# Neighbourhood attention: both heads of a pair in one VectorE instruction each

## The edit

For neighbourhood attention alone, bias, mask, maximum, negated maximum and reciprocal are each one instruction over the two heads of a pair, whose scores stand in neighbouring PSUM banks. The normalisation stays one instruction for each head. The order on VectorE becomes: bias, mask, maximum and negation of pair d, then reciprocal and both normalisations of pair d - 1. The signal a_nm is raised by 2 at once. TensorE's and ScalarE's streams are as they were; window attention keeps its form.

```diff
--- before.py
+++ after.py
@@ -1078,18 +1078,42 @@
                             ins = dve.tensor_copy(q_rot[:, k % 2, :], src)
                         ins.then_inc(s_qd, 1)
 
+            def pair_bias(u, n, p):
+
+                at = 512 * (u % 4)
+                s = PSF[:, at:at + 1024].rearrange("p (h x) -> p h x", h=2)[:, :, 0:256].rearrange("p h (r c) -> p h r c", c=KC)
+                w0 = key_start(n) - n * QC + 16
+                step.done(dve.scalar_tensor_tensor(s, rpbT[:, bass.ds(p * 2, 2), :, w0:w0 + KC], 1.0 / SCALE, s, ALU.mult, ALU.add))
+                step.done(dve.tensor_tensor(s, s, na_mask[:, n, :].unsqueeze(1).unsqueeze(1).to_broadcast([P, 2, ROWS, KC]), ALU.add))
+
+            def neighbourhood(l, todo, p, ub):
+
+                for d in range(len(todo) // 2 + 1):
+                    if d < len(todo) // 2:
+                        u = 2 * d
+                        _, (what, _, n, s0) = todo[u]
+                        c = att[:, u % 8:u % 8 + 2, :]
+                        dve.wait_ge(a_s, ub + (u + 2))
+                        if what == "lat":
+                            pair_bias(u, n, p)
+                        s = PSF[:, 512 * (u % 4):512 * (u % 4) + 1024].rearrange("p (h x) -> p h x", h=2)
+                        step.done(dve.tensor_reduce(c[:, :, 0:1], s[:, :, s0 - 256:512], AX.X, ALU.max))
+                        dve.tensor_scalar(c[:, :, 1], c[:, :, 0], -SCALE, None, ALU.mult).then_inc(a_nm, 2)
+                    if d:
+                        u = 2 * d - 2
+                        c = att[:, u % 8:u % 8 + 2, :]
+                        dve.wait_ge(a_p, ub + (u + 2))
+                        step.done(dve.reciprocal(c[:, :, 0], c[:, :, 2]))
+                        for x in range(2):
+                            part = prob[:, x, todo[u][1][3] - P:640]
+                            dve.tensor_scalar(part, part, c[:, x, 0:1], None, ALU.mult).then_inc(a_n, 1)
+
             def softmax_bias(kind, todo, u, head):
 
                 _, (what, hh, n, s0) = todo[u]
                 lo, mid, _ = score_span(kind, u, s0)
                 if what == "ctx":
                     return 0
-                if kind == NA:
-                    s = PSF[:, lo:mid].rearrange("p (r c) -> p r c", c=KC)
-                    w0 = key_start(n) - n * QC + 16
-                    step.done(dve.scalar_tensor_tensor(s, rpbT[:, head, :, w0:w0 + KC], 1.0 / SCALE, s, ALU.mult, ALU.add))
-                    step.done(dve.tensor_tensor(s, s, na_mask[:, n, :].unsqueeze(1).to_broadcast([P, ROWS, KC]), ALU.add))
-                    return 2
                 if n == LT - 1:
                     s, mask = PSF[:, lo:lo + P], swa_mask[:, 0, :]
                 else:
@@ -1104,7 +1128,7 @@
                 U = len(todo)
                 lat = 2 * NCB
 
-                per = 2 * lat + 2 * U if kind == NA else 4 * NCB + 4 * U + 1
+                per = lat + U if kind == NA else 4 * NCB + 4 * U + 1
                 if kind == NA:
                     dve.wait_ge(s_rpb[l], 16)
                 else:
@@ -1112,9 +1136,11 @@
                 with step.loop(2 if kind == SWA else PAIRS, per) as g:
                     p = g * 2 if kind == SWA else g
                     ub = p * UN[l] + unit_base(l, kind)
-                    if kind == SWA:
+                    if kind == NA:
+                        neighbourhood(l, todo, p, ub)
+                    else:
                         step.done(dve.tensor_copy(sink_st[:], sinks[:, bass.ds(p * 2, 4)]))
-                    for u in range(U + 1):
+                    for u in range(0 if kind == NA else U + 1):
                         if u < U:
                             pp, (what, hh, n, s0) = todo[u]
                             lo, _, hi = score_span(kind, u, s0)
@@ -1122,18 +1148,14 @@
                             dve.wait_ge(a_s, ub + (u + 1))
                             softmax_bias(kind, todo, u, p * 2 + hh)
                             step.done(dve.tensor_reduce(c[:, 0:1], PSF[:, lo:hi], AX.X, ALU.max))
-                            if kind == SWA:
-                                step.done(dve.tensor_scalar(c[:, 0:1], c[:, 0:1], SCALE, sink_st[:, 2 * pp + hh:2 * pp + hh + 1], ALU.mult, ALU.max))
-                                dve.tensor_scalar(c[:, 1:2], c[:, 0:1], -1.0, None, ALU.mult).then_inc(a_nm, 1)
-                            else:
-                                dve.tensor_scalar(c[:, 1:2], c[:, 0:1], -SCALE, None, ALU.mult).then_inc(a_nm, 1)
+                            step.done(dve.tensor_scalar(c[:, 0:1], c[:, 0:1], SCALE, sink_st[:, 2 * pp + hh:2 * pp + hh + 1], ALU.mult, ALU.max))
+                            dve.tensor_scalar(c[:, 1:2], c[:, 0:1], -1.0, None, ALU.mult).then_inc(a_nm, 1)
                         w = u - 1
                         if 0 <= w < U:
 
                             c = att[:, w % 8, :]
                             dve.wait_ge(a_p, ub + (w + 1))
-                            if kind == SWA:
-                                step.done(dve.tensor_tensor(c[:, 2:3], c[:, 2:3], c[:, 3:4], ALU.add))
+                            step.done(dve.tensor_tensor(c[:, 2:3], c[:, 2:3], c[:, 3:4], ALU.add))
                             step.done(dve.reciprocal(c[:, 0:1], c[:, 2:3]))
                             part = prob[:, w % 2, todo[w][1][3] - P:640]
                             dve.tensor_scalar(part, part, c[:, 0:1], None, ALU.mult).then_inc(a_n, 1)
```

## The computation

```python
s_loc = jnp.einsum('brnqhd,brinjhd->bhrnqij', qg, kg).astype(jnp.float32) * scale + bias[None]
s_loc = jnp.where(col_ok[:, :, None, :], s_loc, -jnp.inf)
s_loc = s_loc.reshape(B, H, rows, ncb, NA_QC, kh * NA_KC)
s_ctx = jnp.einsum('brnqhd,bmhd->bhrnqm', qg, k_ctx).astype(jnp.float32) * scale
p = jax.nn.softmax(jnp.concatenate([s_loc, s_ctx], axis=-1), axis=-1).astype(v.dtype)
p_loc = p[..., :kh * NA_KC].reshape(B, H, rows, ncb, NA_QC, kh, NA_KC)
p_ctx = p[..., kh * NA_KC:]
o = jnp.einsum('bhrnqij,brinjhd->brnqhd', p_loc, vg) + jnp.einsum('bhrnqm,bmhd->brnqhd', p_ctx, v_ctx)
```

## The kernel as it stood

| | before |
|---|---|
| time, median of 3 runs (lowest to highest) | 5186.68 us (5166.71 to 5187.19) |
| the profiled execution's own time | 5169.83 us |
| its span in the profile | 5168.0 us |
| TensorE (PE) busy | 4333.9 us, 84% |
| VectorE (DVE) busy | 3305.1 us, 64% |
| ScalarE (ACT) busy | 1220.5 us, 24% |
| L1090, bias, 128x256, 64 times | 27.2 us, 425 ns each |
| L1124, maximum, 160 times | 415 / 691 / 826 ns (lowest, median, highest) |
| chain that ended last | PE 44%, DMA 30%, DVE 18%, ACT 4%, issue 3% |

### Profiler output for the unedited kernel

One profiled execution on the slowest core, in us unless ns is written; L12 is line 12 of the kernel. 1 busy time (PEld: TensorE's weight loads), 2 busy tenths in 40 slices (PEclk: granted clock), 3 DMA queues, 4 the chain that ended last, 5 costly groups with the idle time before them and its releaser, 6 DMA issues.

```text
span 5168.0 us, 40761 instructions
## 1 busy us (share of the span) xinstructions
PE 4333.9 (84%) x12169; PEld 2033.2 (39%) x12169; DVE 3305.1 (64%) x8003; ACT 1220.5 (24%) x3154; POOL 1470.0 (28%) x1365
## 2 busy tenths in 40 slices
PE   7989999878888888888787789789978888888876
PEld 3555555433333333333333235454433333333332
DVE  3256463367777777777787852551157777777786
ACT  1245100022222222222222211440012222222221
POOL 0000011024444444444444420000014444444443
PEclk8999999989999999999999989889989999999999
DMA  4110344269999999999999961112139999999998
GB/s 190 59 40 8 128 164 158 71 277 420 415 418 413 419 410 421 413 421 414 416 419 415 415 267 55 42 47 79 74 143 421 421 419 417 414 415 420 411 420 347
DMA packets 221562, 1516.54 MB, mean 293 GB/s; under 512 B 26026, under 2 KB 26794, under 8 KB 51906
## 3 DMA queue, kind: packets, MB, share of 16 engines
q0 software_dynamic: 195872, 1384.26, 65.3%
q1 hardware_dynamic: 25332, 130.09, 6.8%
q10 hardware_dynamic: 176, 0.08, 0.0%
HBM read 1509.01 MB, written 5.32 MB: 293 GB/s over the span
## 4 chain that ended last, share of the span: by engine, by line
PE 44%; DMA 30%; DVE 18%; ACT 4%; issue 3%; SPq 0%; POOL 0%; DVEq 0%; ACTq 0%; POOLq 0%
DMA arena<-in_peer_uv,expert_u 30%; PE PS L759 15%; PE PS L698 8%; DVE arena L1281 7%; PE PS L703 4%; PE PS L556 4%; PE PS L573 3%; PE PS L717 3%; PE PS L731 2%; PE PS L644 1%; PE PS L634 1%; ACT arena L965 1%; PE PS L598 1%; PE PS L678 1%; ACT arena L960 1%
## 5 line engine op out<-in xcount | busy, mean ns | idle before, releaser
L759 PE MATMUL PS<-arena 128*128 128x512 f32 x5120 | 2421.9, 619 | 631.8 <-ACT arena L965 630.0
L1359 POOL DMA_INDIRECT arena<-in_peer_uv,expert_u x1280 | 1426.9, 1115 | 2793.1 <-PE PS L759 1749.1
L1281 DVE CUSTOM_DVE_ANT_0 arena<-arena,H 128x1024 f32<-128x1024 f32 x1280 | 1545.3, 1224 | 424.4 <-DMA arena<-in_peer_uv,expert_u 411.7
L759 PEld LDWEIGHTS PS<-arena 128*128 128x128 f32 x5120 | 957.1, 195 | 2017.4 <-issue 1147.8
L960 ACT ACTIVATE arena<-arena 128x2 f32<-128x2 f32 x640 | 130.1, 203 | 2125.7 <-DVE arena L1281 2125.5
L965 ACT ACTIVATE arena<-ident,arena 128x128 f32<-128x128 f32 x1280 | 443.9, 394 | 147.7 <-DVE arena L1284 146.8
L731 PE MATMUL PS<-arena 128*128 128x512 f32 (+1 forms) x768 | 312.1, 524 | 1.4 <-ACT arena L808 1.4
L1350 POOL DMA_DIRECT2D modb<-in_ada_t x76 | 40.1, 528 | 802.1 <-DVEq L81 802.1
L1284 DVE TENSOR_TENSOR arena<-arena 128x2 f32<-128x2 f32 x640 | 104.1, 163 | 233.7 <-ACT arena L960 233.7
L731 PEld LDWEIGHTS PS<-arena 128*128 128x128 f32 x768 | 146.5, 191 | 179.1 <-issue 176.1
L698 PE MATMUL PS<-arena,H 128*128 128x512 f32 (+1 forms) x576 | 212.3, 525 | 1.9 <-ACT arena L910 1.9
(11 more groups left out here) (149 smaller groups left out, 3797.0 us busy)
## 6 DMA issues: line engine op xcount, KB each, us to landing
modb<-in_ada_t POOLq DMA_DIRECT2D x80, 512.0 KB, 4.3
arena<-in_peer_uv,expert_u POOLq DMA_INDIRECT x1280, 13.0
H<-in_wgb SPq DMA_DIRECT2D x8, 2304.0 KB, 8.5
arena<-in_wgb SPq DMA_DIRECT2D x8, 2304.0 KB, 8.5
arena<-in_wqs SPq DMA_DIRECT2D x32, 576.0 KB, 8.3
arena<-in_w_tok SPq DMA_DIRECT2D x4, 2048.0 KB, 13.7
arena<-in_wqk SPq DMA_DIRECT2D x8, 1024.0 KB, 4.8
arena<-in_w_out SPq DMA_DIRECT2D x8, 1024.0 KB, 6.7
```

Source lines behind the costliest of these rows:

```text
L759: mm = pe.matmul(PS[:, 2 * e + half, :], diag[:, c % DIAGS, :], UV[:, c % RING, D + half * 512:D + (half + 1) * 512], start=x == 0, stop=x ...
L1281: dve.tensor_tensor_reduce(row, row, H[:, k, :], 1.0, 0.0, ALU.mult, ALU.add, act_in[:, e, s:s + 1]).then_inc(u_dot, 1)
L1359: pool.indirect_dma_start(UV[:, c % RING, :], None, t["peer_uv"][l], bass.IndirectOffsetOnAxis(ap=expert_u[:, n % AHEAD, s:s + 1], axis=0) ...
```

## Expected

The prediction took VectorE to pace neighbourhood attention before, and a ring through TensorE and ScalarE after; 4 x 8 + 4 x 5 = 52 us of delay gave 5238 us, with 5208 to 5268 holding it 8 times in 10.

## Measured

Change in run time: +1.8%.

The changed kernel took 5271.38 us (median of 6 runs, 5262.7 to 5280.72) against 5178.18 us before (6 runs, 5166.4 to 5187.19): ratio 1.0182, 95% interval 1.0161 to 1.0202, so 93 us slower. The forecast was 5238 us, with 5208 to 5268.

What follows compares the result with a forecast made beforehand.

Steps and rivals of the forecast that it cites:

- What joining saves: Neighbourhood attention, VectorE: fixed costs drop, its work on a pair becomes about 4.1 us, alone saving 0.5 us a pair.
- The ring: Neighbourhood attention: normalisation, transposes, copy, scores, bias, mask, maximum take 6.8 us against 4.62, about 2.2 lost per following latent pair.
- some 8: Layer 0 neighbourhood attention: the next projections start some 8 us later in each of four passes.
- VectorE as setting the pace before: Neighbourhood attention before the change: VectorE starts units 2.31 us apart, 4.62 us a pair, all in the chain of waits.
- The step that failed: the clock: TensorE idles more in neighbourhood attention and already shows half speed in places, which could add a few microseconds.
- The sum: Neighbourhood attention: four layer 0 passes 8 us later, four layer 1 passes 5 us later, 52 us together.
- The rival named in advance: Only VectorE's busy time counts: three or four pairs in eight passes save 0.5 us, about 5170 us; no separate chance.

Runs made afterwards that it cites:

- both remedies: Changed kernel with scores of a pair computed one step earlier and 12 (layer 0) or 24 (layer 1) filler transposes in step 2 of each pass: 5196.37 us.

## Review

### Why the prediction was right in its direction and too small

**The main cause.** The change puts the normalisation of both heads of a pair behind bias, mask and maximum of the next pair. TensorE executes in order and transposes those probabilities before it computes the scores that VectorE needs next. That closes a ring, and the idling in it brought TensorE's granted clock down: one pair takes 8.0 to 8.6 us in the trace after, against 4.62 (two units of 2.31 us) before. With TensorE's scores moved ahead of the transposes and its idle stretch filled, and every wide instruction kept, the kernel took 5196 us in place of 5271, against 5178 before; with the new order and the narrow bias, mask and maximum, 5296. Order is the cause, width is not. Passes of layer 0 grew from 45.9 to 60.3 us, of layer 1 from 40.5 to 51.6, which sums to the whole difference of the profiles.

**What joining saves.** The forecast estimated 0.7 us for bias and mask over 512 columns and 1.25 for the maximum over 1,024, from the narrow forms. The trace has 0.70, 0.70 and 1.23 us. That part was right, and so was counting no gain from it where VectorE then waits for scores. The Trainium skill (Perfetto Trace Analysis, Optimizing Scalar/DVE Operations) says that grouping into larger operations can improve throughput if the engine is saturated, and that otherwise, where the engine causes bubbles on others, breaking instructions up may let work be completed sooner. In this case's traces VectorE was saturated in two pairs of a pass (8.65 us busy of 9.20), and yet grouping lost; after it, VectorE was busy for 3.74 us of 8.6. Nor did breaking bias, mask and maximum up again in the new order help: 5296 us, slower by 25. What decided here was what had stood between the instructions that were joined.

**The ring.** The forecast laid one turn of the ring, from one negated maximum to the next, out as 6.8 us. In the changed kernel with filler transposes, a turn at granted clock 1.00 took 6.8 us, each term within 0.1 us of the layout. In layer 0, where the fillers held the mean clock at 0.98, a pass was 8.6 us longer than before; the forecast had said some 8. The mechanism and this size were right for a TensorE at full speed. One reading was too wide: the forecast took VectorE as setting the pace before. That holds for the second pass of layer 0; in the first and third the chain already leaves VectorE after the first latent unit and goes through transposes and scores.

**The step that failed: the clock.** The forecast took all of TensorE's terms at full speed and said of half speed that it "could add a few microseconds". The sum gave 52 us and 93 were measured, so 41 us were missed. (In absolute time it was 33 us, as the three runs then at hand put the kernel before at 5186.68 us and six put it at 5178.18.) The mean granted clock over the neighbourhood passes fell from 0.97 to 0.79 in layer 0 and from 0.91 to 0.76 in layer 1, and TensorE took 31 and 21 us longer for the same matmuls, not all of it in the chain of waits. In the two turns read, the clock was 0.60 and 0.79. Eight transposes rose from 1.34 to as much as 2.13 us and eight score matmuls from 1.11 to 2.06, and both stand in the ring, so a turn took 8.0 to 8.6 us. The filler transposes, which put the clock of some turns back to 1.00 and are otherwise only added work, took the kernel from 5271 to 5236 us: that gives 35 us as the clock's, most of the 41 missed; the rest is not separated. In the profiled executions a pass of layer 0 became 14 us longer, not 8, and one of layer 1 became 11 us longer, not 5.

**The mistake behind it.** The terms were taken from rows of the kernel before at full clock, though that kernel too showed 0.50 in a pair of layer 1. Here the change that stretched every turn lowered the engine's clock too, so the ring had to be priced at both levels: with transposes at 1.09 (twice) and scores at 2.06 the same sum gives 8.6 us. An estimate from these rows: two latent turns in each of eight passes at 1.8 us, and two context turns (half the score matmuls) in each of four at 1.3, add 39 us, and the forecast would have been near 5277 at the slow level. The range's upper end of 5268 left that case out.

**The rival named in advance**, that VectorE's busy time is all that counts and 5170 us follow, fell: VectorE's busy time did fall by 27 us, and the span rose.

The Trainium skill (TensorE: Matmul & The Clock Gate, What's actually happening) describes the clock as throttled by default, with activity releasing it. The traces agree in part: with 3.8 us of nothing to do ahead of the turns the clock went to 0.5 in part of them, and work without purpose put into that stretch brought 1.00 back in the first turn. But with the scores moved ahead, TensorE stayed at 0.50 for 27.5 us while it was busy for 22.0 of them.

What stays open is the last 16.7 us with both remedies. Early scores alone cost the kernel before 14.5 us, so little of it need be the width. The traces put it down only in part to the early scores themselves: in layer 0, at a clock of 1.00, they made the four passes together 0.6 us longer, and the filler transposes take another 5.2 us there. In the profiled executions of both kernels with early scores, 11 to 12 us lie in the window attention of layer 0, whose code is the same in all kernels, at a granted clock of 0.78 and 0.79 against 0.87, and 13 to 15 in the neighbourhood attention of layer 1, at 0.84 and 0.87 against 0.91. Why the clock was lower there, and whether it is so in every execution, is not shown.

### What to carry to other kernels

When instructions of two units are joined, ask what used to be done between them, and who was waiting for it: here the normalisation of the older unit fed, through an in-order engine, the scores of the next. Follow the whole loop from one use of the engine to the next, through every stream whose order is fixed, and compare that length with the busy time saved. Where the loop leaves TensorE idle, price its part at the half clock as well as at the full one, and let the range reach the sum at the half clock.

### What the hardware showed that was not expected

Adding 48 transposes of 128 x 128 a pass, which compute nothing for the output, to the changed kernel made it 35 us faster (5271.38 to 5235.99 us).

A half clock can also set in after short pauses and last. In the changed kernel with scores a step earlier, TensorE's timeline in the third pass of layer 0 (what stands in brackets is its idle time before the row) shows pauses of about 1 us and less, and from there every row at half speed:

```profile
314.65 0.65 PE L648 MATMUL PS<-ident,arena 128*128 128x128 f32 x4 [1.01 <-DVE arena L1113]
316.09 0.63 PE L648 MATMUL PS<-ident,arena 128*128 128x128 f32 x4 [0.78 <-ACT arena L877]
317.48 1.98 PE L633 MATMUL PS<-arena,H 128*64 128x128 f32 x16 [0.76 <-ACT arena L877]
```

and its windows:

```profile
312.60:315.30 2.70, 1.69 (x12) 1.02 (x12) 2.56 (x6) 1.29 (x2) 0.00 (x0) 1.00 0.61 188
...
317.50:345.00 27.50, 22.02 (x119) 14.91 (x120) 9.49 (x25) 11.13 (x32) 0.00 (x0) 0.50 0.00 0
```

It stayed at 0.50 for 27.5 us though busy for 22.02 of them, while the kernel before held 1.00 in a stretch where it was busy for 5.89 of 9.20 us and paused for up to 2.02 us:

```profile
256.66 0.66 PE L644 MATMUL PS<-ident,arena 128*128 128x128 f32 x4 [2.02 <-DVE arena L1139]
```

With 12 transposes put ahead of those scores, the passes of layer 0 fell from 55.2 to 47.6 us (165.5 / 3 to 142.8 / 3). Which of the two levels a stretch gets was not to be read from its own busy share, nor from its own code: the window attention of layer 0, the same in every kernel here, ran at a mean clock of 0.87 in the kernel before and at 0.78 in the same kernel with early scores in neighbourhood attention, and took 137.1 and 148.7 us (one execution each).
